# Triangular solve of the delta rule: one of a pair's two middle copies on VectorE

### Which function is being tuned?

```python
DN_CHUNK, DN_HEADS = 64, 4          # 8 chunks (4 of context, 4 of latents) x 4 heads x 2 directions
lower = jnp.where(strict, jnp.einsum('bhncd,bhnsd->bhncs', kb, k) * decay, 0.0)
eye = jnp.eye(DN_CHUNK, dtype=F32)
tmat = lax.linalg.triangular_solve(eye + lower, jnp.broadcast_to(eye, lower.shape),
                                   left_side=True, lower=True, unit_diagonal=True)
u = tmat @ (v * beta[..., None])
w = tmat @ (kb * jnp.exp(gcum)[..., None])
...
(state, o) = lax.scan(step, ...)    # 8 chunks in order
```

### What does the change do?

The second group of each pair has its `od.a1` product copied by VectorE (`od.a1v`) instead of ScalarE; the first stays with ScalarE. TensorE waits for one signal from each. VectorE's program is reordered to take the copies in: at each level the front pair's copy, then the back pair's subtractions of the level before, a step of the spectra's product, the front pair's subtractions, the back pair's copy, another step. At level 1, which has no back subtraction before it, both copies come ahead of the front subtractions.

```diff
--- before.py
+++ after.py
@@ -3424,8 +3424,8 @@
 
                 if not swap:
                     take("od.dxi", lvl, pair)
-                    for d, u in pair:
-                        s.wait_ge("od.x", lvl - 1, d, u).wait_ge("od.a1", lvl, d, u)
+                    for (d, u), copied in zip(pair, ("od.a1", "od.a1v")):
+                        s.wait_ge("od.x", lvl - 1, d, u).wait_ge(copied, lvl, d, u)
                 else:
                     for d, u in pair:
                         s.wait_ge("od.dxi_half", lvl, d, u)
@@ -3722,7 +3722,7 @@
                         s.wait_ge("od.xt_ps", lvl - 1, d, u)
                         g.activation(od.Xf[d][:, 512 * u:512 * u + 512], counts.bank("od.xt", lvl - 1, d, u)[:, :], ACT.Copy).then_inc(
                             *s.done("od.x", lvl - 1, d, u, empties=("od.xt", lvl - 1, d, u)))
-                    for d, u in pair:
+                    for d, u in pair[0:1]:
                         s.wait_ge("od.a1_ps", lvl, d, u)
                         if lvl == 1:
                             s.wait_ge("od.Y", 0)
@@ -3986,20 +3986,35 @@
                 s.wait_ge("od.a1_ps", 0, d, u)
                 g.tensor_tensor(eights(od.XI[d][:, 2 * u:2 * u + 2, :, :]), idb, in_bank(counts.bank("od.a1", 0, d, u)), SUB).then_inc(
                     *s.done("od.xi", 0, d, u, empties=("od.a1", 0, d, u)))
-            for lvl in range(1, 5):
-                for d, u in od.late:
+            def copy_a1(lvl, d, u):
+                s.wait_ge("od.a1_ps", lvl, d, u)
+                g.tensor_copy(od.Aw[d][:, 512 * u:512 * u + 512], counts.bank("od.a1", lvl, d, u)[:, :]).then_inc(
+                    *s.done("od.a1v", lvl, d, u, empties=("od.a1", lvl, d, u)))
+
+            def update(lvl, pair):
+                for d, u in pair:
                     s.wait_ge("od.dxi_ps", lvl, d, u).wait_ge("od.xi", lvl - 1, d, u)
                     v = eights(od.XI[d][:, 2 * u:2 * u + 2, :, :])
                     g.tensor_tensor(v, v, in_bank(counts.bank("od.dxi", lvl, d, u)), SUB).then_inc(*s.done("od.xi", lvl, d, u, empties=("od.dxi", lvl, d, u)))
-                    if (d, u) in (od.late[1], od.late[3]):
-                        product(1, 2 * (lvl - 1) + ((d, u) == od.late[3]))
-            for d, u in od.late:
-                s.wait_ge("od.dxi_ps", 5, d, u).wait_ge("od.xi", 4, d, u)
-                v = eights(od.XI[d][:, 2 * u:2 * u + 2, :, :])
-                g.tensor_tensor(v, v, in_bank(counts.bank("od.dxi", 5, d, u)), SUB).then_inc(*s.done("od.xi", 5, d, u, empties=("od.dxi", 5, d, u)))
-                s.wait_ge("od.xi", 5, d, u)
-                g.tensor_tensor(eights(od.XIw[d][:, 2 * u:2 * u + 2, :, :]), v, bc(od.bb[:, d, 8 * u:8 * u + 8].unsqueeze(2), (128, 8, 64)), MUL).then_inc(
-                    *s.done("od.xiw", d, u))
+                    if lvl == 5:
+                        s.wait_ge("od.xi", 5, d, u)
+                        g.tensor_tensor(eights(od.XIw[d][:, 2 * u:2 * u + 2, :, :]), v, bc(od.bb[:, d, 8 * u:8 * u + 8].unsqueeze(2), (128, 8, 64)), MUL).then_inc(
+                            *s.done("od.xiw", d, u))
+
+            front, back = od.late[:2], od.late[2:]
+            for lvl in range(1, 6):
+                copy_a1(lvl, *front[1])
+                if lvl > 1:
+                    update(lvl - 1, back)
+                    product(1, 2 * lvl - 3)
+                else:
+                    copy_a1(1, *back[1])
+                update(lvl, front)
+                if lvl > 1:
+                    copy_a1(lvl, *back[1])
+                if lvl < 5:
+                    product(1, 2 * lvl - 2)
+            update(5, back)
 
             def weights_of_state(d, u):
                 s.wait_ge("od.WT_ps", d, u, 1)
```

### Where does the old version spend its time?

One profiled execution on the slowest core, in us unless ns is written; L12 is line 12 of the kernel. 1 busy time (PEld: TensorE's weight loads), 2 busy tenths in 40 slices (PEclk: granted clock), 3 DMA queues, 4 the chain that ended last, 5 costly groups with the idle time before them and its releaser, 6 DMA issues.

```text
span 2696.0 us, 50402 instructions
## 1 busy us (share of the span) xinstructions
PE 2612.8 (97%) x22466; PEld 1890.8 (70%) x22466; DVE 1265.9 (47%) x1987; ACT 822.3 (30%) x1231; POOL 53.7 (2%) x39
## 2 busy tenths in 40 slices
PE   8999999989999999999999999999999999989998
PEld 6889998968333333333333666799999987778998
DVE  3678777565101101101101497656555586554554
ACT  3534335453100000000000303544444453332443
POOL 0000000000000000000000000000000000141000
PEclk9999999999999999999999999999999999999999
DMA  9867767637899999999999423464555441003650
GB/s 377 323 248 299 281 250 281 261 114 297 344 386 420 421 420 421 420 420 420 421 421 420 185 94 119 178 237 179 197 185 176 153 161 44 1 19 123 253 188 32
DMA packets 95201, 686.92 MB, mean 255 GB/s; under 512 B 10624, under 2 KB 11776, under 8 KB 11904
## 3 DMA queue, kind: packets, MB, share of 16 engines
q1 hardware_dynamic: 94400, 681.35, 63.9%
q10 hardware_dynamic: 576, 2.26, 0.2%
HBM read 682.52 MB, written 1.05 MB: 254 GB/s over the span
## 4 chain that ended last, share of the span: by engine, by line
PE 83%; DMA 5%; DVE 5%; SPq 3%; ACT 3%; issue 1%; POOL 0%; DVEq 0%; ACTq 0%
PE ps L548 39%; PE ps L2286 14%; PE ps L968 13%; PE ps L2311 5%; DMA ring<-W 4%; PE ps L848 3%; SPq L4109 3%; PE ps L561 2%; PE ps L2314 2%; PE ps L1771 1%; DMA AR<-W 1%; PE ps L814 1%; PE ps L2294 1%; DVE FR L920 1%; ACT AR L1966 0%
## 5 line engine op out<-in xcount | busy, mean ns | idle before, releaser
L2286 PE MATMUL ps<-AR 128*32 128x512 f32 x2520 | 404.4, 593 | 11.2 <-DMA AR<-W 5.8
L548 PE MATMUL ps<-FR,FR 128*128 128x256 f32 x3120 | 388.8, 284 | 1.2 <-DVE FR L920 0.8
L548 PEld LDWEIGHTS ps<-FR,FR 128*128 128x128 f32 x3120 | 380.2, 192 | 3.3 <-issue 2.7
L920 DVE TENSOR_TENSOR FR<-ring,FR 128x2048 fp32r<-128x2048 f32 x129 | 294.1, 2291 | 143.0 <-ACT FR L904 142.9
L968 PE MATMUL ps<-FR,FR 128*128 128x256 f32 x2832 | 349.1, 283 | 0.0
L2286 PE MATMUL ps<-ring,AR 128*32 128x512 f32 x1960 | 344.5, 592 | 3.5 <-DMA ring<-W 2.1
L2406 DVE TENSOR_TENSOR AR<-AR,ps 128x256 f32<-128x256 f32 x70 | 29.6, 423 | 675.2 <-ACT AR L2369 359.4
L968 PEld LDWEIGHTS ps<-FR,FR 128*128 128x128 f32 x2832 | 343.8, 192 | 0.0
L904 ACT ACTIVATE FR<-ring 128x2048 fp32r<-128x2048 f32 x129 | 244.2, 1906 | 99.8 <-PE ps L968 81.2
L2286 PEld LDWEIGHTS ps<-AR 128*32 128x32 f32 x2520 | 110.5, 110 | 220.7 <-issue 218.5
L2369 ACT ACTIVATE AR<-ps 128x256 f32<-128x256 f32 x70 | 27.0, 386 | 654.1 <-PE ps L2286 654.1
(11 more groups left out here) (514 smaller groups left out, 3525.2 us busy)
## 6 DMA issues: line engine op xcount, KB each, us to landing
ring<-W SPq DMA_DIRECT2D x457, 1024.0 KB, 6.7
AR<-W SPq DMA_DIRECT2D x189, 1024.0 KB, 24.2
XT<-XIN ACTq DMA_DIRECT2D x2, 1024.0 KB, 8.6
cst<-CS SPq DMA_DIRECT2D x1, 1843.0 KB, 17.6
out<-XT SPq DMA_DIRECT2D x4, 256.0 KB, 2.2
sml<-SM SPq DMA_DIRECT2D x1, 970.5 KB, 13.7
cst<-CS ACTq DMA_DIRECT2D x1, 144.5 KB, 7.8
sml<-SM ACTq DMA_DIRECT2D x1, 16.0 KB, 5.2
```

The source lines that it names most:

```text
L548: ins = g.matmul(out, l, r, **kw)
L920: g.tensor_tensor(lo, src, hi.bitcast(F32), SUB).then_inc(*s.done(self.x + ".lo", i, frees=sl))
L2286: ins = g.matmul(bank.ap[group(i), :], mo.hg[e % 2][:, 4 * h + k, group(t)], w[n][:, k, :], start=j == 0 and k == 0, stop=j == 1 and k == ...
```

### How long did it take before?

| what | value |
|---|---|
| median of 3 runs | 2696.63 us (2696.46 to 2699.44) |
| the profiled execution | 2697.85 us, span 2696.0 us |
| PE (TensorE matmul) busy | 2612.8 us (97%) |
| DVE (VectorE) busy | 1265.9 us (47%) |
| ACT (ScalarE) busy | 822.3 us (30%) |
| POOL (GpSimd) busy | 53.7 us (2%) |
| copies `od.Aw` (L3729) | 20 of 591 to 599 ns, first starts 2360.4, last 2402.9 us |
| idle time of ScalarE before them, until TensorE | 8.7 us, 9 times |
| TensorE waiting for them | 5.4 us, 6 times |

### What did the forecast say?

The prediction took the solve as a chain of small hand-overs with everything behind it waiting for TensorE in order. Its terms, -0.3 + 0.6 + 0.2 + 1.9 = +2.4 us, gave 2699.0 us, range 2696.5 to 2701.5.

### Did it help?

About level: a run takes 0.29% more time than it did.

The change makes the kernel slower. The median went from 2697.82 us to 2708.62 us (22 runs each). The ratio of the times is 1.0029, with a 95% interval of 1.0018 to 1.0039, which is +7.8 us (+4.9 to +10.5) on 2697.82. One slow run of each kernel, 9185.75 and 13664.76 us, is not in the ratio. The medians themselves lie 10.8 us apart, more than the ratio gives: six of the runs of the kernel before took 2703.99 to 2710.12 us, as long as those of the change.

A forecast was written before the change was run, and what follows sets the result against it.

The forecast's parts named there:

- The engine order and the late copy: End of level 5: the back pair's copy, behind VectorE's last front update and scaling, lets TensorE start 1.9 us later.
- What that wait costs: TensorE's later start at the end of level 5 enters the sum as +1.9 us, the larger term.
- The front pair's split copies gain nothing behind level 1: Levels 2 to 5: copies end 0.45 us sooner, but TensorE's next product waits for VectorE's back updates, so no gain.
- The levels' small terms: Level 1 gains 0.3 us; levels 2 to 5 lose 0.6; level 3's delayed filter product operation loses 0.2 more.
- Delays reach the end: Behind the solve: everything waits for TensorE in order, no DMA wait of size follows, so shifts arrive one for one.
- The rival, more gained at the levels: Back updates do not hold TensorE, 0.45 us counts at all five levels, later slack absorbs the tail's delay: 2694.4 us.

### Why was the prediction wrong?

The forecast was 2699.0 us (2696.5 to 2701.5), +2.4 us, with 91% on a change within 0.2%. The measured median was 2708.62 us, and the ratio to before 1.0029 (1.0018 to 1.0039), +7.8 us: slower, and outside the range. The main cause is the granted TensorE clock. The last of the copies that moved, at the end of the solve, leaves TensorE idle for 3.21 us instead of 1.30. At the end of that wait the clock falls from 1.00 to 0.50 and stays there for 17 to 24 us of unbroken work, which costs 6.9 to 10.3 us. With this one copy moved alone in the kernel before, the time was 1.0040 of before's (1.0024 to 1.0056). With the change in full but that one copy left on ScalarE, it was 1.0009 (0.9997 to 1.0021), and the clock stayed at 1.00 there. With the change in full but TensorE kept busy in the wait by 22 transposes of no use, it was 0.9994 (0.9983 to 1.0005).

- **The engine order and the late copy: right.** The prediction said that the last copy would come behind VectorE's front subtractions and scalings, end some 2 us later than ScalarE had it done, and start TensorE 1.9 us later. TensorE's wait grew from 1.30 to 3.21 us. The distance from VectorE's first subtraction of level 5 to TensorE's last product grew from 1.70 us (2401.89 to 2403.59) to 3.61 (2404.57 to 2408.18): 1.91 us.
- **What that wait costs: this is the step that failed.** The added wait of 1.9 us was entered into the sum by its length alone. The products behind it were taken to run as before: the sum has no term for TensorE's clock and gives no reason for leaving it out. The traces of two executions of the change show the clock at 0.50 behind the wait, and 10.28 and 6.92 us more for the same products.
- **The front pair's split copies gain nothing behind level 1: right.** TensorE's 0.86 us wait for ScalarE became 0.42 us for VectorE, and then 0.49 us for VectorE's subtraction, which starts 0.60 us behind the copy put ahead of it.
- **The levels' small terms: level 1 right, levels 2 to 5 too large.** Level 1 was to gain 0.3 us, and the front subtractions behind it came 0.34 us sooner, counted from the start of the solve (7.04 us before, 6.70 after). Levels 2 to 5 were to lose 0.6, and 0.2 more where the filter product's operation on VectorE, of 2.66 us before, would run into the front pair's next copy. They lost 0.21: the first subtraction of level 5 came 0.13 us sooner (44.37 us from the start of the solve before, 44.24 after). The operation took 2.05 us this time and ended 0.4 us ahead of that copy; why it was shorter is not shown. The solve as a whole lost 1.78 us in one execution of the change and 1.56 in the other, against the 2.4 forecast.
- **Delays reach the end: right.** From the middle of the scan behind the solve to VectorE's last group of instructions it is 251.35 us in both traces, so nothing there absorbed what was lost.
- **The rival, more gained at the levels: did not come.** It was put at 2694.4 us, with 0.45 us gained at each of the five levels. With the change in full but the last copy, the trace was 0.29 us faster from the start of the solve to the last group of instructions, and the time 1.0009 of before's (0.9997 to 1.0021).

The Trainium skill, TensorE: Matmul & The Clock Gate, HAM oscillation, prices a stretch at the low clock by its length times one half. Worked out by that rule, an estimate, 23.9 and 17.1 us at half speed would cost 12.0 and 8.6 us; the traces show 10.28 and 6.92, somewhat less. Groups of products in these stretches took 1.6 to 1.8 times as long (1.13 us against 0.69, 3.68 against 2.00), not twice.

What stays open: the traces' differences, 12.1 and 8.5 us over the solve and what follows, are larger than those of the times, 7.8 and 4.9. The kernel before scatters too, and the clock has a part in it: its trace shows falls at other places, as at 2300 us, where the fall was longer in the first trace of the change (0.50 and 0.83 in the two rows from 2300 to 2310, against 0.76 and 1.00) and that execution lost 1.6 us ahead of anything the change touches. Of its 30 runs, the ten with a mean granted clock of 0.987 took 2693.63 to 2699.19 us, and the eight with 0.984 or less took 2701.4 to 2708.24. Whether those slower ones lose the clock at this place or at another can't be seen, since no trace of one was taken.

### What carries over to other kernels?

A wait of TensorE has two prices: its length, and what it does to the clock of the work behind it. Before an engine that TensorE waits for is given another task, look up the longest idle stretch of TensorE that results and the granted clock on both sides of it; when a dense stretch follows, one such wait can cost more than its length again: here 3.21 us of idleness were followed by 6.9 and 10.3 us of loss. So a copy that is the last thing TensorE waits for belongs on the engine that is free at that moment, and where both are taken, put it ahead of work that TensorE doesn't wait for (that order was not tried here).

### What did the runs show of the hardware?

- The fall came within about a microsecond of TensorE's return to work, on one side of it or the other, after idle stretches of 3.21, 3.22 and 3.21 us. It did not come after those of 1.30 us, or of 0.67 us behind 2.62 us of transposes.
- The length of one wait does not settle it elsewhere. In the first trace of the change TensorE stood idle for 3.46 us up to 14.47, and the clock was 1.00 in the rows from 10 to 25 us; in that of before it stood idle for 3.49 us up to 14.46, and the row from 15 to 20 us has 0.66. In before a wait of 2.51 us up to 815.64 left it at 1.00. And it fell where TensorE was busy by the records: 5.00 us in each row from 2275 to 2290 of before, with a clock of 0.85, 0.50 and 0.63.
- The way up was slow: TensorE was busy without a gap, and the clock still stayed at 0.50 for 23.9, 23.9 and 17.1 us. So one wait of some 3 us was paid for over some twenty.
- 22 transposes of the identity took 2.62 us at a granted clock of 1.00, 0.12 us each; their result was never read, and the clock was 1.00 behind them too.
- A VectorE copy from PSUM of 128 x 512 numbers took 0.69 us and ScalarE's 0.60; back to back, ScalarE made two in 1.09 us.
